# A hybrid decoder step on eight cores: fillers ahead of the transposing products, exponential ahead of the transposed chunk's eviction

**Trace summary.** One profiled execution on the slowest core, in us unless ns is written; L12 is line 12 of the kernel. 1 busy time (PEld: TensorE's weight loads), 2 busy tenths in 40 slices (PEclk: granted clock), 3 DMA queues, 4 the chain that ended last, 5 costly groups with the idle time before them and its releaser, 6 DMA issues.

```text
span 1641.6 us, 29804 instructions; the slowest of 8 cores (1574.5 to 1641.6 us)
## 1 busy us (share of the span) xinstructions
PE 1275.7 (78%) x10455; PEld 770.0 (47%) x10455; DVE 636.1 (39%) x1528; ACT 557.5 (34%) x1180; POOL 360.8 (22%) x393
## 2 busy tenths in 40 slices
PE   1468899996759989687888858796856299999985
PEld 0244344564547875354444434343432166655552
DVE  0324400120000003566666647574753432343545
ACT  2225322311112222355555435454533400113133
POOL 0000233431213323132334323242331200000000
PEclk9877789998979999889999989998977599999997
DMA  9655578999997995645566363645453990290013
GB/s 216 197 136 157 112 143 167 204 166 144 158 131 134 176 164 98 113 70 104 93 105 115 68 116 51 120 80 95 72 100 76 195 246 17 32 174 1 1 70 137
DMA packets 111512, 195.05 MB, mean 119 GB/s; under 512 B 22148, under 2 KB 62088, under 8 KB 105352
## 3 DMA queue, kind: packets, MB, share of 16 engines
q0 software_dynamic: 43936, 116.94, 44.5%
q1 hardware_dynamic: 67432, 76.21, 17.6%
HBM read 278.58 MB, written 28.30 MB: 187 GB/s over the span
## 4 chain that ended last, share of the span: by engine, by line
PE 52%; DMA 13%; DVE 11%; issue 8%; SPq 7%; ACT 6%; another core or an unknown queue 1%; POOL 1%; DVEq 0%; ACTq 0%; POOLq 0%
PE ps L473 18%; PE ps L1548 12%; SPq L433 5%; PE ps L1089 4%; PE ps L1124 4%; DMA scr_gates<-gst 4%; DMA scr_g<-gT 4%; PE ps L1025 3%; PE ps L1050 3%; DMA stk<-scr_g 2%; DMA xb<-x_norm 2%; PE ps L1402 2%; DVE nm L1216 2%; DVE uT L723 2%; PE ps L1061 1%
## 5 line engine op out<-in xcount | busy, mean ns | idle before, releaser
L473 PE MATMUL ps<-uT,wb 128*128 128x342 bf16 (+5 forms) x1536 | 258.4, 329 | 72.1 <-ACT gst L287 39.0
L1216 DVE TENSOR_REDUCE nm<-ps 128x1 f32<-128x1024 f32 (+3 forms) x192 | 191.3, 998 | 129.3 <-PE ps L1025 51.0
L473 PEld LDWEIGHTS ps<-uT,wb 128*128 128x128 bf16 x1536 | 146.5, 103 | 173.1 <-issue 99.0
L287 ACT ACTIVATE pb<-ps,nm 128x1024 bf16<-128x1024 f32 (+3 forms) x192 | 179.5, 935 | 114.4 <-DVE nm L1216 65.1
L449 POOL DMA_INDIRECT kc<-cache_kT,idx x128 | 127.5, 996 | 263.5 <-PE ps L524 187.0
L1089 PE MATMUL ps<-uT,wb 128*128 128x512 bf16 (+1 forms) x768 | 156.2, 342 | 18.8 <-DVE cT L1317 7.3
L977 POOL DMA_INDIRECT vc<-cache_v,idx x128 | 122.8, 959 | 184.2 <-PE ps L1104 111.1
L797 DVE COPY sS<-ps 128x32 f32<-128x32 f32 x64 | 12.3, 192 | 384.9 <-PE ps L524 384.9
L287 ACT ACTIVATE aT<-ps 128x512 bf16<-128x512 f32 (+1 forms) x160 | 91.8, 574 | 196.4 <-PE ps L1050 141.2
L1548 PE MATMUL ps<-oT,wf 128*128 128x342 bf16 (+1 forms) x768 | 128.8, 310 | 1.7 <-DVE oT L1492 1.2
L1548 PE MATMUL ps<-gcT,wf 128*128 128x342 bf16 (+1 forms) x768 | 128.6, 310 | 0.0
(11 more groups left out here) (187 smaller groups left out, 1670.0 us busy)
## 6 DMA issues: line engine op xcount, KB each, us to landing
wb<-w_in_sl POOLq DMA_DIRECT2D x28, 1024.0 KB, 16.8
wf<-w_out_sl POOLq DMA_DIRECT2D x8, 1024.0 KB, 17.5
wf<-w_pg_sl POOLq DMA_DIRECT2D x8, 1024.0 KB, 15.3
stk<-scr_g SPq DMA_DIRECT2D x48, 142.0 KB
xb<-x_norm SPq DMA_DIRECT2D x8, 764.0 KB, 32.4
xb<-x_norm SPq DMA_DIRECT2D x8, 684.0 KB, 10.6
hT<-x_tok SPq DMA_DIRECT2D x8, 684.0 KB, 29.1
o_yT<-hT SPq DMA_DIRECT2D x8, 684.0 KB, 3.5
```

What stands on the lines that cost most here:

```text
L287: act.activation(out=out, in_=in_, func=func, **kw).then_inc(*ac.mark(*key))
L473: ins = pe.matmul(ps[0:rows, bank(g), 0:n], lhs(c), rhs(c), start=(c == 0), stop=(c == kc_ - 1))
L1216: dve.tensor_reduce(out=nm[:, u % 2, m, p:p + 1], in_=score_view(s, w), axis=AX.X, op=ALU.max, negate=True).then_inc(*vd.mark("nm", s))
```

**Timings so far.**

| | us |
|---|---|
| median of 3 runs (lowest, highest) | 1681.98 (1655.39, 1724.43) |
| the profiled execution's own time | 1642.6 |
| its span, slowest core | 1641.6 |
| attention stage within it, L1025 first to last | 645.6 to 1252.3 |
| busy from 646 to 1260 us: PE | 461.74 |
| the same: DVE | 380.16 |
| the same: ACT | 301.65 |
| mean granted clock, cores 0 to 3 and 4 to 7 | 0.898 and 0.915 |

**Computes.**

```python
def diff_attend(q, k, v, q_pos, k_pos, lam):
    s = jnp.einsum("bqhmd,bkhmd->bhmqk", q, k).astype(jnp.float32) * (HEAD_DIM ** -0.5)
    mask = k_pos[None, :] <= q_pos[:, None]
    s = jnp.where(mask, s, NEG_INF)
    p = jax.nn.softmax(s, axis=-1)
    a = p[:, :, 0] - lam * p[:, :, 1]
    return jnp.einsum("bhqk,bkhe->bqhe", a.astype(v.dtype), v)
...
    z = u @ w_in
    q, k, v, gate_a, cu, gate_c = jnp.split(z, IN_SPLITS, axis=-1)
...
    o = attn_fn(q, k, v, lam)
    o = rms_norm(o, g_subln) * (1.0 - lam_init)
    o_att = o.reshape(b, s, ATT_WIDTH) * jax.nn.silu(gate_a)
    ca, cb = jnp.split(cu, 2, axis=-1)
    g = ca * jax.nn.sigmoid(cb)
    hist = jnp.concatenate([conv_hist.astype(g.dtype), g], axis=1)
    c = causal_dwconv(hist, w_dw, b_dw)
```

**Modification.** On PE, the second half of a step's fillers moves from behind `pe_turn` to ahead of it; `pe_values` still follows. On ACT, the exponential of the step's scores moves from behind the eviction of the transposed chunk to ahead of it. No instruction is added or taken away.

```diff
                 pe_scores(s)
             for part in mine[0:half]:
                 pe_part(*part)
+            for part in mine[half:]:
+                pe_part(*part)
             k = CHUNK_AT.get(s)
             if k is not None:
                 pe_turn(k)
-            for part in mine[half:]:
-                pe_part(*part)
             if k is not None and k >= 1:
                 pe_values(k - 1)
...
                 act_step(("ssq", u), junk[:], osb[u // 2 % 2][:, u % 2], AF.Square, accum_out=ssq[:, u // 2 % 2, u % 2:u % 2 + 1])
+            if s < NP:
+                act_exp(s)
             k = CHUNK_AT.get(s)
             if k is not None:
...
                 act_step(("aT", k), aT[k % 2][:, 0:w, :], ps[:, 4, 0:128 * w].rearrange("p (j t) -> p j t", t=128), AF.Copy)
-            if s < NP:
-                act_exp(s)
```

**Forecast.** The prediction took PE to set the attention stage's pace, busy about three quarters of the time. Costs of 20 and 10 us less 14 us returned gave +16 us on 1682 us, thus 1698 us, range 1655 to 1745 us.

**After the run.** Slower: a run takes 1.3% more time than it did.

| | before | after |
|---|---|---|
| median of 4 runs each (lowest, highest), us | 1668.68 (1632.71, 1724.43) | 1671.70 (1665.07, 1716.79) |
| ratio after/before, 95% interval | | 1.013 (1.0069 to 1.019) |
| span of the profiled execution, slowest core, us | 1641.6 | 1664.0 |
| attention stage (first to last L1025), mean of cores 0 to 3, us | 609.0 | 635.8 |
| the same, cores 4 to 7, us | 579.3 | 609.2 |

A forecast was written before the change was run, and what follows sets the result against it.

The forecast's parts named there:

- Behind the filler the 0.50 us of products are added whole, about 20 us: On PE, products no longer fill time while fillers wait: 6 waits for the stack's DMA, 30 to 40 others; about 20 us.
- The next transposing products wait for maximum, exponential and eviction; 64 units at 0.15 us, 10 us: On ACT, eviction of 160 chunks behind the exponential; after unit ends DVE's late maximum delays PE, adding 10 us.
- Half of the 29 us of waits for ScalarE come back, 14 us: PE's waits for ACT, 13.5 us for exponentials and 15.7 us for chunk evictions, were to shrink by 14 us.
- the products come later in their step: Transposing products on PE, moved behind the fillers; one ground for the 14 us given back, with no size of its own.
- The late exponential held the scores; both waits go, 1653 us: Strongest way to a gain: scores and DVE freed, both PE waits on ACT go, no filler wait grows; 1653 us.

**Why the prediction was right, and where it was wrong.**

Forecast was a loss of 16 us, about 1.0%, most likely within 2%, with 1698 us in a range of 1655 to 1745. Measured was a ratio of 1.013 (1.0069 to 1.019), or some 21 us, and a median of 1671.7 us; the 1698 us started from a median before of 1682 us, which one more run moved to 1668.7. The direction and the size of the whole were right. How the loss is shared between the two halves of the change was not, so that the sum came so near is luck in part: the forecast put 20 us on TensorE's order and 10 us on ScalarE's, and alone they cost about 8 and 26 us on cores 4 to 7.

**Main cause.** The loss comes from ScalarE's order. With the exponential ahead of the chunk's eviction as the only change the kernel took 1.0183 times the time of before (1.0068 to 1.0299); with the fillers ahead of the transposing products on TensorE as the only change it took 1.0007 (0.9942 to 1.0072). Cores 4 to 7, which scatter less, had a mean span of 1604.0 us before, 1629.7 us with ScalarE's order alone and 1611.9 us with TensorE's alone (standard errors 1.5, 3.7 and 2.1). The eviction now stands behind an exponential that itself waits for VectorE's row maximum, while the finished chunk lies in its one PSUM bank. TensorE's wait for that eviction rose from 13.7 to 37.8 us on cores 0 to 3 (2.9 to 22.5 us on the others).

**"Behind the filler the 0.50 us of products are added whole, about 20 us."** The mechanism was seen, in about that size: TensorE's waits ahead of its fillers, those for a DMA left out, grew by 17 us on cores 0 to 3 and by 13 us on the others with TensorE's order alone (45.1 to 62.5, 37.8 to 50.5 us), and by 20 us on both where ScalarE's new order was already there. Its waits for the stack's DMA, which the forecast had counted in, went from 52.5 to 46.5 us on the first and from 62.6 to 67.0 on the others, which shows no growth. As a price in time the term was far too large, because the move saves other waits: alone it cost 8 us on cores 4 to 7 and at most 0.7%, and beside ScalarE's order the products, coming later, waited 20 us less for the eviction. The step from which the 0.50 us were read is also no clean case: ScalarE had the same products only 1.3 us after the end that the profile gives them (it starts their eviction at 831.24 us, having idled 2.03 us for them).

**"The next transposing products wait for maximum, exponential and eviction; 64 units at 0.15 us, 10 us."** The mechanism was right and the term was mis-sized: ScalarE's order alone cost 1.8%, some 30 us, and 26 us on cores 4 to 7. With the exponential ahead of the eviction in only 16 steps, the second ones after a unit's end, where the maximum stands behind the unit's closing work, the kernel took 1.0087 times as long (1.0038 to 1.0135): 0.0087 x 1642 us, the time of the kernel before there, is 14 us, or 0.9 us for each such step. In these steps, on core 2, the eviction started 3.5 us after the products' end instead of 0.5 us. It is not these steps alone either: with the whole change but the 16 steps put back, the wait was still 27.4 us, twice that of before. In part it stands behind the first chunks of the units with three chunks.

**"Half of the 29 us of waits for ScalarE come back, 14 us."** Little came back. The scores' wait for ScalarE was 13.9 us and is 14.3 us on cores 0 to 3; on cores 4 to 7 it fell from 12.5 to 8.0 us, while the wait for the eviction there grew by 20 us. Where the maximum comes last, taking the exponential first cannot start it earlier: in the step looked at it started 0.15 us after the end of the maximum before and after. The part that "the products come later in their step" gives back is real, 20 us, but only against the loss that ScalarE's order makes.

**"The late exponential held the scores; both waits go, 1653 us."** This way to a gain did not occur. In the old order the eviction filled the time in which ScalarE waited for the maximum.

**What stays open.** TensorE's new order took the wait for the eviction from 59.0 us (ScalarE's order alone) down to 37.8 us and lengthened the waits of the fillers by as much; whether it gives time back beside ScalarE's order is not shown, as 1.0183 and 1.013 have overlapping intervals. How the rest of the loss is shared among the other steps is open too: with the exponential ahead in the first steps after a unit's end alone the wait grew by 16 us, and neither two runs nor cores 4 to 7 (1607.2 against 1610.7 us) showed a loss, while in all other steps alone it cost 1.0208 (1.0091 to 1.0326). How much of the loss the single PSUM bank of the chunks carries is known roughly only. With two banks the wait went from the transposing products to the products with V (22.6 us), which stand right behind them and need the same eviction; but the new order then made cores 4 to 7 longer by 7 us (standard error 4.5, three executions of one kernel) and not by 22 to 29.

**What to carry to other kernels.**

In an engine that works its queue in order, put first what is ready first, and read that from the timeline in the worst step, not in the mean one: here an eviction whose data had been there for 2 us cost 0.5 us ahead of a waiting instruction and held a bank for 3 us behind it. Moving an instruction ahead gains nothing where its own last input does not come earlier; look at the time between that input's end and its start (here 0.15 us) before expecting anything. Before a second buffer is built against a wait, see who else needs the same result right afterwards. And price a reordering by its own run: the waits that it makes and the waits that it saves were both near 20 us here, and the time showed only what was left.

**What was not expected.**

- A tenth of the evictions carries much of the loss: 16 of 160 are enough for 0.87% of the kernel, while the 62 in the first steps after a unit's end raised TensorE's wait by 16 us without a loss that the runs could show.
- TensorE's new order, which costs at most 0.7% alone (1.0007), doubles the scores' wait for ScalarE, from 13.9 to 27.2 us (12.5 to 18.0 on cores 4 to 7). A wait doubled in the profile is not yet time lost.
- The attention stage of one kernel differed between the dies by 30 us in one execution (579.3 and 609.0 us in the kernel before), so waits were compared within one die.
